# Transposing two sequences' window keys ahead of the last two page tiles, with those tiles' keys in two other PSUM banks

## The chip, the core and the metric

The kernel runs on one core of one Trainium2 chip. The metric is the device time of one execution in microseconds (us); lower is better. Of the kernel before, three runs took 1382.03, 1383.14 and 1384.54 us, so the median is 1383.14 us.

## The reference, cut to what matters

The program is one inference step of a two-layer decoder trunk, for a prompt of 256 tokens and for eight sample sequences of four tokens each, in float32. Each layer mixes a sparse attention over a paged cache, a dilated attention and a gated merge, and ends in an MLP. The change lies in the sparse attention of the eight samples. For each of them the reference gathers eight pages of 128 cached positions and computes three attentions from them and from a window of the last 512 positions:

```python
past = pool[page_table].reshape((dec_b, past_len) + pool.shape[2:])
...
hid = jax.nn.gelu(jnp.einsum('bnchf,cfe->bnche', chunks[:, :-1], w1h[:, 0])
                  + jnp.einsum('bnchf,cfe->bnche', chunks[:, 1:], w1h[:, 1])
                  + pe_term[:, None, :])
cmp = jnp.einsum('bnche,ced->bnchd', hid, w2)
...
ls = jnp.einsum('bhgqd,bhqkld->bhgqkl', qh, kvs[..., 0, :])
...
lw = jnp.einsum('bhgqd,bkhd->bhgqk', qh, kvw[:, :, 0]) + bias_nsa[:, :, t5_bucket(dist_w)]
```

`lc` (not shown), `ls` and `lw` are the scores against compressed blocks, selected page rows and window rows. All keys lie in memory with one position to a row. For scores, TensorE wants the head dimension on the partitions, so each tile of keys has to be transposed first.

## The kernel before, in words

Every instruction is written by hand for its engine, in program order, and semaphores order the engines against each other. The eight samples are handled as two groups of four. Group 0 is finished first; most page tiles of group 1 are transposed during group 0's softmax. This text is about the stretch where group 1 begins (`g == 1`), once in each layer.

A page tile `t` (0 to 31; 16 to 31 belong to group 1) holds 128 positions of one sample. It lands by DMA in one of eight slots of SBUF. Even tiles are issued from SyncE's queue (line 622), odd ones from GpSimd's (line 904). Tiles 30 and 31 land in slots that lie in `yT`, tiles 28 and 29 in slots in `qd`, so the names in the trace tell them apart. For each tile TensorE does two things in `second_tile`. `transposed_keys` makes two transposes of the keys into bank 2 or 3 of PSUM, alternating by `t % 2`; ScalarE copies them to `kt` (`keep_keys`, line 1034) and counts `kt_ev`. Then `transposed_cmp` makes four transposes of `regrouped`, which ScalarE has rearranged from the tile (`regroup`, line 1024), into bank 0 or 1; VectorE copies those to the arena (`keep_cmp`, line 1460) and counts `t_ev`. A tile 32 holds prompt rows and has only the second part. The kernel starts group 1's block with tile `K1_AHEAD` = 24.

After the tiles come the window keys. They are loaded by SyncE (`load_kv(3)`, line 647, four transfers of 256 KB into `kv_ring`), which issues them between tiles 28 and 30. `window_keys(i)` makes four transposes for one sample `i` into bank 2, 3, 0 or 1. ScalarE copies samples 0 and 1 out (line 1127), but only after the last page scores, since the copies go over `kt`; VectorE copies samples 2 and 3 (line 1555). `page_scores(1, 3)` multiplies the last four page tiles with the queries. When all four copies of window keys are done (`kw_a`, `kw_d`), TensorE computes the window scores and goes on to the compression (`compress`), a long run of matmuls on `w_ring`. In the trace all matmuls of the program have the line of one helper, 2012, and all transposes line 2016.

In this order TensorE's work of the stretch was: tile 30, tile 31, tile 32, window keys 0, page scores, window keys 1, 2 and 3, window scores. Three of its waits matter here:

```python
pe.wait_ge(kt_ev.sem, kt_ev.after(l, 16 * g + 15))   # window keys 0: bank 2 was copied out
...
pe.wait_ge(t_ev.sem, t_ev.after(l, 17 * g + 16))     # window keys 2: tile 32's copy has left bank 0
...
pe.wait_ge(kw_d.sem, kw_d.after(l, 2 * g + 2))       # window scores
```

Of the kernel before, what the change touches and what calls it, by code (L numbers as in the profile page):

```python
# [131 lines left out]
K1_AHEAD = 24  # L132
# [24 lines left out]
def kv_landed(k):  # L157

    return 16 * sum(KV_DMAS[k % 2:k + 1:2])
# [91 lines left out]
def build(nc, x_prompt, x_sample, cache_nsa_kv, cache_nsa_win, cache_dil_w128, cache_dil_w512, cache_dil_w2048,  # L251
# [11 lines left out]
    with ExitStack() as ctx:  # L263
# [3 lines left out]
        def sig(name, per_layer, start=0):  # L267
            return Sig(ctx.enter_context(nc.semaphore(name)), per_layer, start)
# [6 lines left out]
        def bank(b, a=0, n=512, p0=0, p1=128):  # L275
            return psum[p0:p1, b * 512 + a:b * 512 + a + n]
# [183 lines left out]
        kt_ev = sig("kt_kept", 32)  # L460
# [15 lines left out]
        dn_y, dn_o, dn_ot = sig("nsa_y_kept", 2), sig("nsa_o_kept", 2), sig("nsa_o_transposed", 2)  # L476
# [4 lines left out]
        kv_rdy = [sig(f"kv_{s}", 16 * sum(KV_DMAS[s::2])) for s in range(2)]  # L481
# [71 lines left out]
        def _(sp):  # L553
# [44 lines left out]
            for l in range(layers):  # L598
# [115 lines left out]
                for _, issue, x in sorted(todo, key=lambda e: e[0]):  # L714
                    issue(x)
# [146 lines left out]
        def half(t):  # L862

            return slice(HALF * t, HALF * t + HALF)

        def z_bank(l, i):

            return ((0, 1, 0, 4), (2, 3, 1, 4))[l][i]

        def kv_after(l, k):  # L870

            return kv_rdy[k % 2].after(l, kv_landed(k))
# [114 lines left out]
        def _(act):  # L987
# [12 lines left out]
            for l in range(layers):  # L1000
# [18 lines left out]
                def regroup(t):  # L1019

                    s = t % PG_SLOTS
                    act.wait_ge(pg_rdy[s].sem, pg_rdy[s].after(l, 32 * (t // 8 + 1) if t < 32 else 144))
                    act.wait_ge(cmpt.sem, cmpt.after(l, max(t - 1, 0)))
                    A.copy(regr[:, t % 2].rearrange("p f (s d) -> p s f d", s=2),  # L1024
                           pg_slot[s][:, :, 0:256].rearrange("p s (f d) -> p s f d", f=4)).then_inc(rg.sem, 1)


                def keep_keys(t, b):

                    g, n = t // 16, t % 16  # L1030
                    act.wait_ge(kst.sem, kst.after(l, t + 1))
                    if n and n % 4 == 0:
                        act.wait_ge(k_scores.sem, k_scores.after(l, 5 * g + n // 4))
                    A.copy(kt4[:, n % 4].rearrange("p (q s) -> p s q", s=2),
                           bank(b, 0, 256).rearrange("p (s q) -> p s q", s=2)).then_inc(kt_ev.sem, 1)
# [83 lines left out]
                for g in range(2):  # L1119
                    for t in range(K1_AHEAD, 32 if g else K1_AHEAD):  # L1120
                        regroup(t + 1)
                        keep_keys(t, 2 + t % 2)
                    for i in range(2):
                        act.wait_ge(wint.sem, wint.after(l, 4 * g + i + 1))
                        if i == 0:
# [882 lines left out]
        def _(pe):  # L2008
# [5 lines left out]
            def tr(out, in_):  # L2014
                n = in_.shape[0]
                return T.transpose(out, in_, ident[0:n, 0:n])  # L2016
# [77 lines left out]
            for l in range(layers):  # L2094
# [26 lines left out]
                def transposed_keys(t, b):  # L2121
                    pe.wait_ge(pg_rdy[t % PG_SLOTS].sem, pg_rdy[t % PG_SLOTS].after(l, 32 * (t // 8 + 1)))
                    for s in range(2):
                        last = tr(bank(b, 128 * s, 128), pg_slot[t % PG_SLOTS][:, s, 256:384])
                    last.then_inc(kst.sem, 1)

                def transposed_cmp(t, b):
                    pe.wait_ge(rg.sem, rg.after(l, t + 1))
                    for f in range(4):
                        last = tr(bank(b, 128 * f, 128), regr[:, t % 2, f])  # L2130
                    last.then_inc(cmpt.sem, 1)
# [137 lines left out]
                def second_tile(t):  # L2269

                    if t >= 18:
                        pe.wait_ge(kt_ev.sem, kt_ev.after(l, t - 1))
                    transposed_keys(t, 2 + t % 2)
                    if t >= 18:
                        pe.wait_ge(t_ev.sem, t_ev.after(l, t - 1))
                    transposed_cmp(t, t % 2)
# [42 lines left out]
                for g in range(2):  # L2319
                    def window_keys(i):  # L2320
                        for m in range(4):
                            last = tr(bank((2, 3, 0, 1)[i], 128 * m, 128), kvring[:, (3 * g) % 2, 512 * i + 128 * m:512 * i + 128 * m + 128])
                        last.then_inc(wint.sem, 1)

                    for t in range(K1_AHEAD, 32 if g else K1_AHEAD):
                        second_tile(t)
                        if t % 4 == 0:
                            page_scores(1, t % 16 // 4 - 1)
                    if g:
                        pe.wait_ge(t_ev.sem, t_ev.after(l, 31))  # L2330
                        transposed_cmp(32, 0)
                    pe.wait_ge(kv_rdy[(3 * g) % 2].sem, kv_after(l, 3 * g))
                    pe.wait_ge(kt_ev.sem, kt_ev.after(l, 16 * g + 15))
                    window_keys(0)
                    page_scores(g, 3)
                    window_keys(1)
                    if g == 0:
                        pe.wait_ge(tm_ev.sem, tm_ev.after(l, 18))
                    pe.wait_ge(t_ev.sem, t_ev.after(l, 17 * g + 16))
# [384 lines left out]
            l = layers - 1  # L2724
# [73 lines left out]
```

## Time and profile before

| What | Value |
|---|---|
| median of three runs | 1383.14 us |
| the profiled execution | 1382.38 us, of it 1380.6 us span |
| TensorE matmul busy | 1302.3 us, 94% of the span |
| VectorE busy | 636.8 us, 46% |
| ScalarE busy | 347.1 us, 25% |
| share of TensorE on the chain that ended last | 87% |
| the stretch in layer 0, layer 1 | about 222 to 232 us, 888 to 898 us of the span |

The profile is of one execution. Its span is the time from the first to the last instruction; 1.78 us of the execution lie around it. A row of a timeline gives the start, the length, the engine, the source line, the operation, what it writes and reads, and in brackets how long its engine had been idle before and what it waited for. Matmuls are pipelined, so one of them lasts longer than the distance to the next.

### The profile page before, as it was taken

How to read it: one execution, taken by the hardware profiler on the slowest of the kernel's cores; microseconds unless marked ns; L12 is line 12 of the kernel's file. 1: busy time of each engine (PE TensorE's matmuls, PEld its weight loads, DVE VectorE, ACT ScalarE, POOL GpSimd, SP SyncE). 2: the span in 40 equal slices, each digit the busy share in tenths (PEclk: the TensorE clock that was granted, in tenths of full speed). 3: DMA queues.
4: the chain of work that ended last, by engine and by line, in shares of the span. 5: the costliest groups of instructions: out<-in, count | busy, mean ns of one | idle time of the engine just before them, and what ended most of it. 6: DMA issues, size and time to landing. Idle time of an engine off the chain costs nothing.

```text
span 1380.6 us, 26989 instructions
## 1 busy us (share of the span) xinstructions
PE 1302.3 (94%) x10506; PEld 1153.6 (84%) x10506; DVE 636.8 (46%) x1430; ACT 347.1 (25%) x988; POOL 159.1 (12%) x268
## 2 busy tenths in 40 slices
PE   7969978999999999999999999799999999999997
PEld 4769766777767999999989987577777699999997
DVE  3445345444422356654155533554444234765435
ACT  1223333344320122200033332523433012210001
POOL 1101354200000100000101124440000010000000
PEclk9989999999999999999999999999999999999999
DMA  9867865786576468984654796666857547799451
GB/s 287 229 181 198 218 206 134 205 279 225 195 230 239 123 210 283 313 290 153 174 159 134 213 223 197 169 197 227 284 172 228 185 143 238 259 287 336 155 181 35
DMA packets 213275, 289.75 MB, mean 210 GB/s; under 512 B 14282, under 2 KB 201884, under 8 KB 211868
## 3 DMA queue, kind: packets, MB, share of 16 engines
q1 hardware_dynamic: 193957, 191.17, 46.4%
q10 hardware_dynamic: 9143, 71.66, 13.9%
q0 software_dynamic: 10048, 25.19, 7.2%
q8 instruction: 84, 1.38, 0.4%
q14 instruction: 43, 0.35, 0.1%
HBM read 278.07 MB, written 72.49 MB: 254 GB/s over the span
## 4 chain that ended last, share of the span: by engine, by line
PE 87%; DMA 4%; DVE 4%; ACT 2%; issue 1%; SPq 1%; ACTq 0%; DVEq 0%
PE psum L2012 79%; PE psum L2016 8%; DMA toep_scratch<-arena 3%; DMA w<-in_cmp_w 1%; DVE pt L1744 1%; DMA pages<-out 0%; DMA yT<-in_cache_nsa_kv 0%; DVE logit L1635 0%; SPq L647 0%; DVE logit L1800 0%; DVE logit L1616 0%; ACT pt L1157 0%; DVE arena L1822 0%; ACT logit L1234 0%; DVE pt L1555 0%
## 5 line engine op out<-in xcount | busy, mean ns | idle before, releaser
L2012 PE MATMUL psum<-arena,w_ring 128*128 128x144 f32 (+4 forms) x3040 | 415.3, 295 | 1.7 <-DVE arena L1824 1.7
L2012 PEld LDWEIGHTS psum<-arena,w_ring 128*128 128x128 f32 x3040 | 395.3, 190 | 14.7 <-issue 3.4
L2012 PE MATMUL psum<-xT,w_ring 128*128 128x288 f32 (+1 forms) x1120 | 235.8, 359 | 3.3 <-ACT kt L1266 3.3
L2012 PEld LDWEIGHTS psum<-xT,w_ring 128*128 128x128 f32 x1120 | 180.4, 191 | 39.6 <-issue 6.7
L2012 PE MATMUL psum<-arena 128*128 128x144 f32 (+4 forms) x1114 | 157.6, 302 | 0.1
L2012 PEld LDWEIGHTS psum<-arena 128*128 128x128 f32 (+2 forms) x1114 | 135.6, 189 | 9.4 <-issue 7.4
L2012 PE MATMUL psum<-pt,w_ring 128*128 128x144 f32 (+2 forms) x432 | 67.5, 298 | 1.5 <-ACT logit L1084 1.1
L2012 PEld LDWEIGHTS psum<-pt,w_ring 128*128 128x128 f32 x432 | 58.1, 190 | 8.8 <-ACT logit L1084 4.7
L1478 DVE TENSOR_TENSOR arena<-w_ring 128x512 f32<-128x512 f32 x48 | 33.2, 691 | 67.6 <-PE psum L2012 58.0
L972 POOL TENSOR_TENSOR arena<-arena 128x144 f32<-128x144 f32 x24 | 11.7, 488 | 418.3 <-DVE arena L1859 417.1
L1744 DVE COPY pt<-psum 128x512 f32<-128x512 f32 x28 | 19.4, 691 | 85.2 <-PE psum L2016 85.2
L2016 PE MATMUL psum<-ident,regrouped 128*128 128x128 f32 x364 | 55.5, 282 | 2.9 <-ACT regrouped L1024 2.7
L1460 DVE COPY arena<-psum 128x512 f32<-128x512 f32 x58 | 39.8, 688 | 34.8 <-PE psum L2016 33.8
L2016 PEld LDWEIGHTS psum<-ident,regrouped 128*128 128x128 f32 x364 | 43.7, 145 | 8.8 <-issue 3.9
L1481 DVE TENSOR_TENSOR w_ring<-w_ring 128x512 f32<-128x512 f32 x70 | 47.9, 684 | 0.0
L2016 PE MATMUL psum<-ident,arena 128*128 128x128 f32 (+3 forms) x222 | 37.1, 287 | 10.1 <-DMA arena<-in_x_sample 7.9
L2012 PE MATMUL psum<-pt,arena 128*64 128x128 f32 (+1 forms) x432 | 42.5, 281 | 4.0 <-DVE pt L1744 3.1
L2012 PEld LDWEIGHTS psum<-pt,arena 128*64 128x64 f32 (+1 forms) x432 | 35.1, 148 | 11.2 <-DVE pt L1744 8.1
L910 POOL DMA_DIRECT2D w_ring<-in_cache_nsa_kv x64 | 38.3, 599 | 40.0 <-issue 40.0
L1363 ACT COPY arena<-psum 128x144 f32<-128x144 f32 x6 | 1.7, 278 | 163.0 <-PE psum L2012 163.0
L910 POOL DMA_DIRECT2D kv_ring<-in_cache_nsa_kv x64 | 38.1, 595 | 37.2 <-issue 37.2
L2016 PE MATMUL psum<-ident,logit 128*128 128x128 f32 (+2 forms) x210 | 34.0, 296 | 8.3 <-DVE logit L1666 7.7
(353 smaller groups left out, 1778.3 us busy)
## 6 DMA issues: line engine op xcount, KB each, us to landing
w_ring<-in_w_ff SPq DMA_DIRECT2D x64, 1024.0 KB, 6.4
w_ring<-in_w_in SPq DMA_DIRECT2D x44, 1024.0 KB, 6.4
out<-in_cache_dil_w ACTq DMA_DIRECT2D x8, 1984.0 KB
w_ring<-in_w_o SPq DMA_DIRECT2D x8, 1024.0 KB, 7.3
out<-in_cache_nsa_win ACTq DMA_DIRECT2D x8, 992.0 KB
pages<-in_cache_nsa_kv POOLq DMA_DIRECT2D x32, 192.0 KB, 4.6
pages<-in_cache_nsa_kv SPq DMA_DIRECT2D x32, 192.0 KB, 5.2
arena<-in_cache_dil_w SPq DMA_DIRECT2D x46, 128.0 KB, 5.3
```

What stands on the lines that cost most here:

```text
L910: pool.dma_start(buf[64 * (m % 2):64 * (m % 2) + 64, 256 * (m // 2):256 * (m // 2) + 256].rearrange("p (s f) -> p s f", s=2), page(b, m)[: ...
L972: P.tensor_tensor(relu[:, 0, half(t)], res[:, 0, half(t)] if c == 1 else relu[:, 0, half(t)], res[:, c, half(t)], ALU.add).then_inc(added. ...
L1363: A.copy(p1_kept, bank(bank_set(q)[0], 0, HALF)).then_inc(p1_ev.sem, 1)
L1460: V.tensor_copy(cmp_cols(t), bank(b).rearrange("p (f n h j) -> p f j h n", f=4, n=8, h=2)).then_inc(t_ev.sem, 1)
L1478: V.tensor_tensor(s1, a21, a22, ALU.add).then_inc(dlink.sem, 1)
L1481: V.tensor_tensor(a21, a11, a21, ALU.subtract)
L1744: V.tensor_copy(pt[:, 6 * (u % 2):6 * (u % 2) + n, :].rearrange("p a b -> p (a b)"), bank(0, 0, 128 * n)).then_inc(pt_d.sem, 1)
L2012: return T.matmul(out, w, x, start=start, stop=stop, **kw)
L2016: return T.transpose(out, in_, ident[0:n, 0:n])
```

## The change

`key_bank` sends the keys of tiles 30 and 31 to banks 6 and 7 in place of 2 and 3, in `keep_keys` and in `transposed_keys`. For group 1, the loop over tiles ends at 29. Then TensorE waits for the window keys' transfers and for tile 29's key copy (`kt_ev` 30), makes window keys 0 and 1 into banks 2 and 3, waits for `dn_y` of group 0 (the last reader of bank 6), and only then does tiles 30 and 31. The window keys 0 and 1 are gone from their old places. Group 0 keeps its order.

```diff
--- before.py
+++ after.py
@@ -863,6 +863,10 @@
 
             return slice(HALF * t, HALF * t + HALF)
 
+        def key_bank(t):
+
+            return 2 + t % 2 + (4 if t >= 30 else 0)
+
         def z_bank(l, i):
 
             return ((0, 1, 0, 4), (2, 3, 1, 4))[l][i]
@@ -1119,7 +1123,7 @@
                 for g in range(2):
                     for t in range(K1_AHEAD, 32 if g else K1_AHEAD):
                         regroup(t + 1)
-                        keep_keys(t, 2 + t % 2)
+                        keep_keys(t, key_bank(t))
                     for i in range(2):
                         act.wait_ge(wint.sem, wint.after(l, 4 * g + i + 1))
                         if i == 0:
@@ -2270,7 +2274,7 @@
 
                     if t >= 18:
                         pe.wait_ge(kt_ev.sem, kt_ev.after(l, t - 1))
-                    transposed_keys(t, 2 + t % 2)
+                    transposed_keys(t, key_bank(t))
                     if t >= 18:
                         pe.wait_ge(t_ev.sem, t_ev.after(l, t - 1))
                     transposed_cmp(t, t % 2)
@@ -2322,18 +2326,28 @@
                             last = tr(bank((2, 3, 0, 1)[i], 128 * m, 128), kvring[:, (3 * g) % 2, 512 * i + 128 * m:512 * i + 128 * m + 128])
                         last.then_inc(wint.sem, 1)
 
-                    for t in range(K1_AHEAD, 32 if g else K1_AHEAD):
+                    for t in range(K1_AHEAD, 30 if g else K1_AHEAD):
                         second_tile(t)
                         if t % 4 == 0:
                             page_scores(1, t % 16 // 4 - 1)
                     if g:
+                        pe.wait_ge(kv_rdy[(3 * g) % 2].sem, kv_after(l, 3 * g))
+                        pe.wait_ge(kt_ev.sem, kt_ev.after(l, 30))
+                        window_keys(0)
+                        window_keys(1)
+                        pe.wait_ge(dn_y.sem, dn_y.after(l, 1))
+                        for t in range(30, 32):
+                            second_tile(t)
+                    if g:
                         pe.wait_ge(t_ev.sem, t_ev.after(l, 31))
                         transposed_cmp(32, 0)
-                    pe.wait_ge(kv_rdy[(3 * g) % 2].sem, kv_after(l, 3 * g))
-                    pe.wait_ge(kt_ev.sem, kt_ev.after(l, 16 * g + 15))
-                    window_keys(0)
+                    if g == 0:
+                        pe.wait_ge(kv_rdy[0].sem, kv_after(l, 0))
+                        pe.wait_ge(kt_ev.sem, kt_ev.after(l, 15))
+                        window_keys(0)
                     page_scores(g, 3)
-                    window_keys(1)
+                    if g == 0:
+                        window_keys(1)
                     if g == 0:
                         pe.wait_ge(tm_ev.sem, tm_ev.after(l, 18))
                     pe.wait_ge(t_ev.sem, t_ev.after(l, 17 * g + 16))
```

The order of TensorE's instructions, in layer 0, from tile 29's `regrouped` transposes to the window scores. `kv_ring` is window keys, `yT` the keys of tiles 30 and 31, `kt,qn` scores. Before:

```order
L2016 MATMUL psum<-ident,regrouped 128x128 x4
L2016 MATMUL psum<-ident,yT 128x128 x2
L2016 MATMUL psum<-ident,regrouped 128x128 x4
L2016 MATMUL psum<-ident,yT 128x128 x2
L2016 MATMUL psum<-ident,regrouped 128x128 x8
L2016 MATMUL psum<-ident,kv_ring 128x128 x4
L2012 MATMUL psum<-kt,qn 32x256 x4
L2016 MATMUL psum<-ident,kv_ring 128x128 x12
```

And now, where the helpers' lines are four further down:

```order
L2020 MATMUL psum<-ident,regrouped 128x128 x4
L2020 MATMUL psum<-ident,kv_ring 128x128 x8
L2020 MATMUL psum<-ident,yT 128x128 x2
L2020 MATMUL psum<-ident,regrouped 128x128 x4
L2020 MATMUL psum<-ident,yT 128x128 x2
L2020 MATMUL psum<-ident,regrouped 128x128 x8
L2016 MATMUL psum<-kt,qn 32x256 x4
L2020 MATMUL psum<-ident,kv_ring 128x128 x8
```

Eight transposes of window keys moved from both sides of the page scores to ahead of tile 30. Nothing was added or dropped.

The same engine at the end of that piece, with the semaphores that its instructions wait for: `tcmp_kept` is `t_ev`, VectorE's copies of `regrouped` transposes; `kt_kept` is `kt_ev`; `kv_1` the window keys' transfers. Before:

```order
L2016 MATMUL psum<-ident,regrouped 128x128 [waits regrouped_done,tcmp_kept]
L2016 MATMUL psum<-ident,regrouped 128x128 x3
L2016 MATMUL psum<-ident,kv_ring 128x128 [waits kt_kept,kv_1]
L2016 MATMUL psum<-ident,kv_ring 128x128 x3
L2012 MATMUL psum<-kt,qn 32x256 [waits kt_kept]
L2012 MATMUL psum<-kt,qn 32x256 x3
L2016 MATMUL psum<-ident,kv_ring 128x128 x4
L2016 MATMUL psum<-ident,kv_ring 128x128 [waits tcmp_kept]
L2016 MATMUL psum<-ident,kv_ring 128x128 x7
```

And now:

```order
L2020 MATMUL psum<-ident,regrouped 128x128 [waits regrouped_done,tcmp_kept]
L2020 MATMUL psum<-ident,regrouped 128x128 x3
L2016 MATMUL psum<-kt,qn 32x256 [waits kt_kept]
L2016 MATMUL psum<-kt,qn 32x256 x3
L2020 MATMUL psum<-ident,kv_ring 128x128 [waits tcmp_kept]
L2020 MATMUL psum<-ident,kv_ring 128x128 x7
```

The page scores follow tile 32 directly, and the wait for tile 32's copy stands directly behind the page scores. The orders of VectorE, ScalarE, GpSimd and SyncE are the same as before.

## Rows read from the trace of the kernel before

**Rows 1.** The page's first part: busy time and share of the span.

```profile
PE 1302.3 (94%) x10506; PEld 1153.6 (84%) x10506; DVE 636.8 (46%) x1430; ACT 347.1 (25%) x988; POOL 159.1 (12%) x268
```

**Rows 2.** Waits of TensorE over the whole span: us in total, times, longest.

```profile
PE psum L2016 <- DMA yT<-in_cache_nsa_kv: 4.7, 2, 2.5
PE psum L2012 <- DVE pt L1555: 4.2, 4, 1.1
```

**Rows 3.** Timeline of TensorE in layer 0: start, length, instruction, idle before.

```profile
222.33 0.60 PE L2016 MATMUL psum<-ident,regrouped 128*128 128x128 f32 x4
225.38 0.41 PE L2016 MATMUL psum<-ident,yT 128*128 128x128 f32 x2 [2.45 <-DMA yT<-in_cache_nsa_kv]
...
227.61 0.63 PE L2016 MATMUL psum<-ident,regrouped 128*128 128x128 f32 x4 [0.16 <-ACT regrouped L1024]
228.07 0.60 PE L2016 MATMUL psum<-ident,kv_ring 128*128 128x128 f32 x4
228.60 0.64 PE L2012 MATMUL psum<-kt,qn 128*32 128x256 f32 x8
229.17 1.53 PE L2016 MATMUL psum<-ident,kv_ring 128*128 128x128 f32 x12
231.74 0.62 PE L2012 MATMUL psum<-kt,qn 128*32 128x512 f32 x2 [1.03 <-DVE pt L1555]
```

**Rows 4.** The same timeline in layer 1.

```profile
888.26 0.60 PE L2016 MATMUL psum<-ident,regrouped 128*128 128x128 f32 x4
891.08 0.41 PE L2016 MATMUL psum<-ident,yT 128*128 128x128 f32 x2 [2.22 <-DMA yT<-in_cache_nsa_kv]
...
893.56 0.63 PE L2016 MATMUL psum<-ident,regrouped 128*128 128x128 f32 x4 [0.42 <-ACT regrouped L1024]
...
895.13 1.53 PE L2016 MATMUL psum<-ident,kv_ring 128*128 128x128 f32 x12
```

**Rows 5.** Chain of waits around the gap: layer 0, then layer 1.

```profile
219.13 6.11 DMA yT<-in_cache_nsa_kv
...
885.88 6.89 DMA pages<-out
```

**Rows 6.** Window keys' transfers in layer 0: issues with first and last start, landing.

```profile
L647 SPq DMA_DIRECT2D kv_ring<-in_cache_nsa_win x4: 383/498/507, 214.9 to 216.4; - x4
...
DMA to landing us min/median/max: 2.9/3.7/5.3
```

**Rows 7.** The same in layer 1.

```profile
L647 SPq DMA_DIRECT2D kv_ring<-in_cache_nsa_win x4: 385/500/514, 880.8 to 882.4; - x4
...
DMA to landing us min/median/max: 2.8/3.7/5.5
```

**Rows 8.** All transfers that line 647 issues in the whole span.

```profile
DMA to landing us min/median/max: 2.8/6.7/11.3
```

**Rows 9.** Timeline of ScalarE in layer 0: tile 29's keys, then window keys 0 and 1.

```profile
222.24 0.40 ACT L1034 COPY kt<-psum 128x256 f32<-128x256 f32 x1 [0.67 <-PE psum L2012]
...
229.37 1.09 ACT L1127 COPY kt<-psum 128x512 f32<-128x512 f32 x2 [1.61 <-PE psum L2012]
```

**Rows 10.** Timeline of VectorE in layer 0: tile 32's copy, then window keys 2 and 3.

```profile
228.28 0.69 DVE L1460 COPY arena<-psum 128x512 f32<-128x512 f32 x1
...
230.30 0.69 DVE L1555 COPY regrouped<-psum 128x512 f32<-128x512 f32 x1 [1.34 <-PE psum L2016]
230.91 0.68 DVE L1555 COPY pt<-psum 128x512 f32<-128x512 f32 x1
```

**Rows 11.** VectorE in layer 1: tile 32's copy.

```profile
894.23 0.69 DVE L1460 COPY arena<-psum 128x512 f32<-128x512 f32 x1 [0.35 <-PE psum L2016]
```

**Rows 12.** ScalarE in layer 1: group 0's output copied from bank 6.

```profile
881.70 0.27 ACT L1216 COPY pt<-psum 128x128 f32<-128x128 f32 x1
```

**Rows 13.** Last issue of group 1's values by GpSimd in layer 0, such transfers' median landing, and the values' matmuls in the chain.

```profile
260.36 0.77 POOL L912 DMA_DIRECT2D kv_ring<-in_cache_nsa_win  x1 [1.23 <-issue]
...
kv_ring<-in_cache_nsa_win POOLq DMA_DIRECT2D x8, 256.0 KB, 6.2
...
272.20 10.29 PE psum L2012 x176
```

## The prediction, written before the changed kernel ran

> **What bounds the kernel now.** I read the busy table first, then TensorE's waits, then the timelines of the stretch that the change touches, and last the chain of waits and the transfers. TensorE is busy 94% of the span [rows 1], so only two things shorten the kernel: less work on TensorE, or less idle time of it. The idle time that this stretch holds is in two lines: 4.7 us in two waits for tile 30's transfer into `yT`, and 4.2 us in four waits for VectorE's copies of window keys, two of the four in group 1 [rows 2]. In layer 0 the reader sees the first one as the 2.45 us before 225.38 and the second one as the 1.03 us before 231.74 [rows 3]; in layer 1 the first is 2.22 us [rows 4]. The chain of waits runs through this place in both layers: a transfer to `yT` in layer 0, the prompt rows for tile 32 (`pages<-out`) in layer 1 [rows 5]. Between the two waits TensorE works nearly without a break, and what it does there stands on the path to the end.
>
> **What the change moves.** Eight transposes per layer leave that busy piece and go in front of the first wait. Their price comes from two rows: twelve such transposes take 1.53 us and four take 0.60 us, so eight more cost 0.93 us, and the distance from one to the next is 0.93 / 8 = 0.116 us [rows 3].
>
> *Do they fit into the gap?* In layer 0 the four transposes of tile 29 start at 222.33 and take four distances (0.46 us), so TensorE is free to issue at 222.8 [rows 3]. The new wait asks for two things. Tile 29's key copy ends at 222.24 + 0.40 = 222.64 [rows 9]. The last of the four window transfers is issued at 216.4 and, if it is the slowest to land, is there at 216.4 + 5.3 = 221.7 [rows 6]. So the eight run from 222.8 to 223.7, and 1.7 us remain before tile 30 starts at 225.38. In layer 1 TensorE is free at 888.7, the transfers are in at 882.4 + 5.5 = 887.9 [rows 7], the eight end at 889.6 and 1.4 us remain before 891.08 [rows 4]. The cost in the new place is nothing, and what hides it is the wait for tile 30. Queued behind the new wait on TensorE is tile 30 itself, for which ScalarE and VectorE wait; if the cover were gone it would cost up to 0.93 us a layer, plus whatever the transfers are late.
>
> The wait for group 0's output copy, which frees bank 6, costs nothing: that copy ends in layer 1 at 881.97, nine microseconds before tile 30 [rows 12]. The banks themselves have the same copies by the same engine behind them, so I cost the change of bank at zero.
>
> *What comes off the path?* Tiles 30, 31 and 32 keep their times, since transfers and ScalarE set them. In layer 0 tile 32's four transposes start at 227.61 [rows 3]. The page scores need four distances plus the step to another shape, which is 228.60 - 228.07 = 0.53 us, and so start at 228.14 in place of 228.60; they take 229.17 - 228.60 = 0.57 us and end their issue at 228.71. Before, window keys 2 started four distances into the row of twelve, at 229.17 + 0.46 = 229.63. If nothing else held them, they would now start at 228.71, 0.92 us earlier.
>
> But something is late next. Window keys 2 go to bank 0, from which VectorE has to copy tile 32 first. That copy starts at 228.28 and ends at 228.97 [rows 10], and nothing in the change makes it earlier. From the end of such a VectorE copy to the TensorE instruction that waited for it, the trace shows 231.74 - (230.91 + 0.68) = 0.15 us [rows 3, 10]. So window keys 2 start at 229.12, which is 0.51 us earlier than 229.63, and the other 0.41 us of the 0.92 us turn into a new wait of TensorE behind the page scores. In layer 1 the same sum is 894.23 + 0.69 + 0.15 = 895.07 against 895.13 + 0.46 = 895.59 [rows 4, 11]: 0.52 us.
>
> Behind that the piece is unchanged: window keys 2 and 3, two VectorE copies, window scores. ScalarE's two copies follow the page scores and are then 0.46 us earlier, ending near 230.0 [rows 9], a microsecond before VectorE's second copy at 231.08; so VectorE still ends last, and the window scores start near 231.23 in layer 0.
>
> *Does the gain reach the end?* The rest of group 1 is computed from these scores on, and what follows is TensorE's run of matmuls. Only what starts at a time of its own could take the gain back. The nearest is the group's values, which GpSimd issues without waiting for this stretch: the last issue is over at 261.13, such a transfer lands in 6.2 us (a median), which makes 267.3, and the values' matmuls start at 272.20 [rows 13]. They would start half a microsecond earlier and still find the data 4 us old.
>
> **Bounds and sum.** The unknown is where window keys 2 start. From one side, a gain of nothing, if the copy of tile 32 or the step to TensorE is later by 0.5 us than in the trace; from the other 0.92 us, if nothing holds them. I take the value of the copy's own row, 0.51 and 0.52 us, since that copy has the same length and the same start before and after. Together 1.03 us, which makes 1381.3 us of the profiled execution's 1382.38 (1380.6 of span and 1.78 around it). The median of the runs shown is 0.76 us above that execution; from it the forecast is 1383.14 - 1.03 = **1382.1 us**. With the ends kept: 1383.14 - 1.84 = 1381.3 to 1383.1 us.
>
> The order of the transfers bears the whole argument. The trace shows the window keys 3.5 us ahead of tile 30 in layer 0 (221.7 against 219.13 + 6.11 = 225.24) [rows 5, 6]; both are issued by SyncE, the window keys first. The Trainium skill (DMA: Bandwidth & Descriptors, section "Two DMAs through the same engine are not ordered") says that within a queue transfers start in order but that nothing promises an end in order. By that rule the lead is a fact of this run and no promise, and at its worst the time would be that of the slower rival below, 1388.5 us; by the row the lead is larger than the change needs, and the sum stays at 1382.1 us.
>
> **Rivals.**
> - *All of it comes off:* the copy of tile 32 is not what ends last, and both layers gain 0.92 us, 1381.3 us. For it speaks that 0.41 us is a small wait, against it that VectorE's copy can't start before tile 32's transposes are done, and the wait is in the program's order.
> - *Nothing comes off:* the freed time turns into waiting, at window keys 2 or later in the group's softmax, 1383.1 us. For it: the new wait already takes 0.41 of 0.92 us, and it sits behind VectorE. Against it: the copy ends 0.66 us before window keys 2 started, and each later wait hangs on these scores.
> - *Slower, by one mechanism:* the window keys land later than tile 30 minus eight transposes, that is after 225.38 - 0.93 = 224.45 in layer 0, 8.1 us after the last issue. Then tile 30, which was the end of the wait, is queued behind them on TensorE. With the longest landing that line 647 shows anywhere, 11.3 us [rows 8], they would be there at 227.7, tile 30 would start at 228.6 in place of 225.38, and a layer would lose 3.2 - 0.5 = 2.7 us: 1388.5 us with both. For it: the fourth transfer already took 5.3 us against 2.9 us for the quickest. Against it: the 11.3 us belong to other transfers, and it would take 2.8 us more than the trace shows.
>
> **How the numbers follow.** Forecast 0.70; all of it 0.10; nothing 0.12; slower by late window keys 0.04; and 0.04 for a larger gain that I can't name. A difference of 0.2%, or 2.8 us, is about what a measurement of this kernel can tell from no change; the runs shown differ by 2.5 us among themselves. All three middle cases lie within it, so the same case holds 0.89, faster 0.06 (the unnamed gain, and a little of the spread of the runs), slower 0.05. The range takes the middle cases, 1381.3 to 1383.1, and about 1 us on either side for the runs' spread: 1380.3 to 1384.2 us.
>
> **What would show it.** Right: the eight `kv_ring` transposes stand in the gap before tile 30 and end more than a microsecond before it; tile 30 still waits for its transfer; the page scores follow tile 32; a new wait of about 0.4 us for VectorE's line 1460 stands behind them; the window scores come 0.5 us earlier after tile 32 than before. Wrong: a wait of TensorE for `kv_ring`'s transfer with tile 30 later behind it; no new wait behind the page scores; or a gain here that is gone again by the group's values at 272 us.

## The result, and the profile after

The forecast of 1382.1 us was wrong, and in its sign. The changed kernel takes 1386.9 us (median of 17 runs, 1383.6 to 1391.72) beside 1384.0 us for the kernel before on the same chip (17 runs, 1382.03 to 1386.44). The ratio is 1.0024, with a 95% interval from 1.0017 to 1.0031. The execution that left the profile is the longest of the 17, 1391.72 us with a span of 1390.1 us, so its total is not the typical one; the order of events in it is.

The page's first part, to compare with [rows 1]:

```profile
PE 1306.7 (94%) x10506; PEld 1157.2 (83%) x10506; DVE 636.4 (46%) x1430; ACT 347.2 (25%) x988; POOL 158.9 (11%) x268
```

The numbers of instructions are the same, and TensorE is busy 4.4 us longer with the same 10506 matmuls. That is a first hint that some of them ran at a lower clock; the granted clock below bears it out.

TensorE's waits after (us in total, times, longest), to compare with [rows 2]:

```profile
PE psum L2020 <- ACT kt L1038: 7.3, 2, 4.1
...
PE psum L2016 <- DVE pt L1559: 4.2, 4, 1.1
```

The wait for `yT`'s transfer, 4.7 us, is gone from the list, and a longer one for ScalarE's key copy (line 1038) stands in its place. VectorE's line is unchanged.

TensorE's timeline in layer 0 after, to compare with [rows 3]:

```profile
224.56 0.60 PE L2020 MATMUL psum<-ident,regrouped 128*128 128x128 f32 x4
229.23 1.94 PE L2020 MATMUL psum<-ident,kv_ring 128*128 128x128 f32 x8 [4.07 <-ACT kt L1038]
230.96 0.63 PE L2020 MATMUL psum<-ident,yT 128*128 128x128 f32 x2
231.39 1.06 PE L2020 MATMUL psum<-ident,regrouped 128*128 128x128 f32 x4
...
233.87 0.64 PE L2016 MATMUL psum<-kt,qn 128*32 128x256 f32 x8
234.72 1.09 PE L2020 MATMUL psum<-ident,kv_ring 128*128 128x128 f32 x8 [0.22 <-DVE arena L1464]
236.85 0.62 PE L2016 MATMUL psum<-kt,qn 128*32 128x512 f32 x2 [1.04 <-DVE pt L1559]
```

The eight `kv_ring` transposes were meant to stand in the gap. They stand behind it, and ahead of tile 30. They also take 1.94 us, where twelve took 1.53 us before. In layer 1, to compare with [rows 4]:

```profile
898.98 1.94 PE L2020 MATMUL psum<-ident,kv_ring 128*128 128x128 f32 x8 [3.24 <-ACT kt L1038]
900.71 0.64 PE L2020 MATMUL psum<-ident,yT 128*128 128x128 f32 x2
...
905.12 1.10 PE L2020 MATMUL psum<-ident,kv_ring 128*128 128x128 f32 x8
907.26 0.62 PE L2016 MATMUL psum<-kt,qn 128*32 128x512 f32 x2 [1.04 <-DVE pt L1559]
```

ScalarE's timeline in layer 0 after says why:

```profile
224.47 0.40 ACT L1038 COPY kt<-psum 128x256 f32<-128x256 f32 x1 [0.67 <-PE psum L2016]
228.19 0.62 ACT L1028 COPY regrouped<-yT 128x512 f32<-128x512 f32 x1 [3.32 <-DMA yT<-in_cache_nsa_kv]
228.71 0.38 ACT L1038 COPY kt<-psum 128x256 f32<-128x256 f32 x1
```

The loop there is `regroup(t + 1)` and then `keep_keys(t)`. Tile 29's key copy is the row at 228.71. It is queued behind the regrouping of tile 30, and that waits for tile 30's own transfer. So the new wait for tile 29's keys is in fact a wait for tile 30. The row at 224.47 is tile 28's copy: its wait is for `L2016`, the scores of the quarter before, for which only each fourth tile's key copy waits (`n % 4 == 0`). The chain of waits after shows the same order, where in [rows 5] TensorE followed the transfer directly:

```profile
221.36 6.80 DMA yT<-in_cache_nsa_kv
228.21 0.50 issue
228.71 0.39 ACT kt L1038
229.09 0.14 issue
229.23 3.23 PE psum L2020 x14
```

And the window keys' transfers, to compare with [rows 6]: issued from 217.1 us on, the last of them landed at 218.6 + 5.3 = 223.9 us at the latest, 5 us before it was used.

```profile
L647 SPq DMA_DIRECT2D kv_ring<-in_cache_nsa_win x4: 380/500/507, 217.1 to 218.6; - x4
...
DMA to landing us min/median/max: 2.8/3.7/5.3
```

Last, the granted clock in layer 0 after (busy time of each engine in each stretch; the number behind POOL's is TensorE's granted clock, 1.00 for 2.4 GHz and 0.50 for 1.2 GHz):

```profile
222.00:225.10 3.10, 3.10 (x28) 2.03 (x26) 2.07 (x3) 2.20 (x6) 1.67 (x3) 1.00 1.04 244
225.10:229.20 4.10, 0.06 (x1) 0.00 (x0) 0.69 (x1) 1.01 (x3) 1.91 (x4) 0.98 0.81 170
229.20:232.50 3.30, 3.27 (x16) 3.30 (x17) 0.01 (x1) 0.79 (x2) 2.33 (x4) 0.50 0.19 65
```

In before, the stretch behind the gap ran at full clock:

```profile
225.30:229.20 3.90, 3.42 (x29) 2.29 (x29) 2.07 (x3) 2.46 (x6) 2.24 (x4) 1.00 0.22 67
```

TensorE was fully busy, then idle for 4.07 us, and its next 3.3 us ran at 1.2 GHz: eight transposes took 230.96 - 229.23 = 1.73 us from their start to the next instruction, 0.22 us each against 0.116 us at full clock.

*Where the 9.5 us between the two profiled spans lie.* TensorE is already 2.2 us late before the first changed instruction (the offset at 217 us is 2.23 us). The stretch in layer 0 adds 2.9 us (2.23 to 5.11 us at the window scores) and the one in layer 1 2.7 us (6.88 to 9.57 us). Of the first, 0.7 us is tile 30's own transfer, 6.80 us long here and 6.11 us in before [rows 5]; nothing shows that the change made it longer. Around 290 us 2.5 us come from a stop of TensorE for no wait that the profile shows, 2.58 us where before waited 1.75 us for ScalarE's line 1266, and from a fall of the clock behind it. The part between there and layer 1's stretch gives 0.75 us back. At most the two stretches, 5.6 us, are the change's; the rest lies where both kernels have the same instructions.

A measure for all runs below is the time from the start of tile 30's regrouping on ScalarE, which waits for tile 30's transfer in every profile here, to the window scores on TensorE. In before it is 231.74 - 225.26 = 6.48 us in layer 0 and 897.69 - 890.97 = 6.72 us in layer 1; after, 236.85 - 228.19 = 8.66 us and 907.26 - 897.94 = 9.32 us.

### The profile page after: what moved, and what is told of

Its sections match the earlier page's. It is cut to its first block, busy times and chain, and to the rows that moved or that the text cites. A ratio compares the mean times of both kernels' runs of the same rounds, so it can differ in the third digit from the quotient of the medians.

```text
span 1390.1 us, 26989 instructions
## 1 busy us (share of the span) xinstructions
PE 1306.7 (94%) x10506; PEld 1157.2 (83%) x10506; DVE 636.4 (46%) x1430; ACT 347.2 (25%) x988; POOL 158.9 (11%) x268
## 4 chain that ended last, share of the span: by engine, by line
PE 87%; DMA 4%; DVE 4%; issue 2%; ACT 2%; SPq 1%; ACTq 0%; DVEq 0%
PE psum L2016 79%; PE psum L2020 8%; DMA toep_scratch<-arena 3%; DMA yT<-in_cache_nsa_kv 1%; DMA w<-in_cmp_w 1%; DVE pt L1748 1%; DVE logit L1639 0%; SPq L647 0%; DVE logit L1804 0%; DVE logit L1620 0%; ACT pt L1161 0%; DVE arena L1826 0%; ACT logit L1238 0%; DVE pt L1559 0%; DVE logit L1635 0%
## 5 line engine op out<-in xcount | busy, mean ns | idle before, releaser
L2016 PE MATMUL psum<-arena,w_ring 128*128 128x144 f32 (+4 forms) x3040 | 415.3, 295 | 1.7 <-DVE arena L1828 1.7
L2016 PEld LDWEIGHTS psum<-arena,w_ring 128*128 128x128 f32 x3040 | 395.3, 190 | 14.7 <-issue 3.4
L2016 PE MATMUL psum<-xT,w_ring 128*128 128x288 f32 (+1 forms) x1120 | 237.3, 361 | 4.1 <-issue 2.6
L2016 PEld LDWEIGHTS psum<-xT,w_ring 128*128 128x128 f32 x1120 | 181.5, 192 | 40.7 <-issue 9.2
L2016 PE MATMUL psum<-arena 128*128 128x144 f32 (+4 forms) x1114 | 157.6, 302 | 0.1
L2016 PEld LDWEIGHTS psum<-arena 128*128 128x128 f32 (+2 forms) x1114 | 135.6, 189 | 9.4 <-issue 7.4
L2016 PE MATMUL psum<-pt,w_ring 128*128 128x144 f32 (+2 forms) x432 | 67.5, 298 | 1.5 <-ACT logit L1088 1.1
L2016 PEld LDWEIGHTS psum<-pt,w_ring 128*128 128x128 f32 x432 | 58.1, 190 | 8.8 <-ACT logit L1088 4.7
L2016 PE MATMUL psum<-pt,arena 128*64 128x128 f32 (+1 forms) x432 | 42.5, 281 | 4.0 <-DVE pt L1748 3.1
L2016 PEld LDWEIGHTS psum<-pt,arena 128*64 128x64 f32 (+1 forms) x432 | 35.1, 148 | 11.2 <-DVE pt L1748 8.1
```

What stands on the lines that cost most here:

```text
L2016: return T.matmul(out, w, x, start=start, stop=stop, **kw)
```

## The experiments

The theories were these. *A, blocked copy:* the wait asks for a copy that stands behind tile 30's regrouping. *B, late transfers:* the rival of the prediction. *C, clock:* the longer idle time lets the granted clock fall, and the work behind it pays. Kernels of the first four runs were timed beside 35 runs of before (median 1383.81 us).

**The order on ScalarE exchanged, in the changed kernel**

```diff
                     for t in range(K1_AHEAD, 32 if g else K1_AHEAD):
+                        if t == 29:
+                            keep_keys(t, key_bank(t))
+                            regroup(t + 1)
+                            continue
                         regroup(t + 1)
                         keep_keys(t, key_bank(t))
```

> The changed kernel, but on ScalarE the copy of tile 29's keys stands ahead of the rearranging of tile 30 (group 1 only). Theory A (the window keys wait for tile 29's key copy, which in ScalarE's program stands behind the rearranging of tile 30, and that waits for tile 30's transfer): with the swap the copy ends about 0.7 us after tile 29's transposes, the eight window transposes stand in the gap ahead of the transfer, and the time is what I had forecast for the change, 1.0 us under the kernel before. Theory B (the window keys' transfers land late, or reading them while transfers run is slow): the swap changes nothing, 2.9 us over the kernel before as with the change. Theory C (the longer idle time drops TensorE's clock, and that alone costs): as A, since the idle time is short again; the profile would show a granted clock of 1.00 in both cases, so this run does not part A from C.

Measured: 1381.42 us (12 runs), ratio 0.9988, 0.9978 to 0.9997. TensorE in layer 0:

```profile
223.51 0.60 PE L2024 MATMUL psum<-ident,regrouped 128*128 128x128 f32 x4
224.25 1.06 PE L2024 MATMUL psum<-ident,kv_ring 128*128 128x128 f32 x8
226.62 0.41 PE L2024 MATMUL psum<-ident,yT 128*128 128x128 f32 x2 [1.31 <-DMA yT<-in_cache_nsa_kv]
...
230.17 1.09 PE L2024 MATMUL psum<-ident,kv_ring 128*128 128x128 f32 x8 [0.22 <-DVE arena L1468]
232.30 0.62 PE L2020 MATMUL psum<-kt,qn 128*32 128x512 f32 x2 [1.04 <-DVE pt L1563]
```

This is the picture that the prediction drew: the eight transposes directly behind tile 29, tile 30 still waiting for its transfer, a small wait for VectorE behind the page scores. The measure is 5.79 and 5.78 us, 0.69 and 0.94 us under before, where 0.51 and 0.52 us were forecast. (Of layer 1's 0.94 us, 0.35 us is tile 32's regrouping, which starts 1.48 us after tile 30's here and 1.83 us after it in before.) Theory A holds; B falls, since no transfer was changed. Nor were the new banks the cause: tiles 30 and 31 still use 6 and 7.

**The same exchange alone, in the kernel before**

```diff
+                        if t == 29:
+                            keep_keys(t, 2 + t % 2)
+                            regroup(t + 1)
+                            continue
```

> The kernel before with the swap on ScalarE alone, no window keys moved. All theories: tile 30's keys go to bank 2 and wait for tile 28's copy only, so nothing waits for the swapped copy; within 0.5 us of the kernel before. If it were faster by as much as the swap in the changed kernel, the swap itself would be the gain.

Measured: 1384.08 us (12 runs), ratio 1.0002, 0.9993 to 1.0011. The exchange gives nothing of its own, so the gain of the run before it is the move's. Its profile shows something else: the measure is 7.52 and 7.22 us, since the clock fell behind the gap in both layers (0.56 and 0.53 over the 3.5 to 3.9 us behind it). TensorE had been idle for 2.86 us in layer 0 and 2.65 us in layer 1. In layer 0 four transposes then took 1.09 us in place of 0.63 us:

```profile
225.39 0.41 PE L2020 MATMUL psum<-ident,yT 128*128 128x128 f32 x2 [2.86 <-DMA yT<-in_cache_nsa_kv]
226.04 1.09 PE L2020 MATMUL psum<-ident,regrouped 128*128 128x128 f32 x4 [0.24 <-ACT regrouped L1024]
```

Yet the median is that of before. So before may pay for such a fall in some of its executions too; its one profile, which stayed at 1.00 there, can't tell.

**The wait alone, in the kernel before**

```diff
                     for t in range(K1_AHEAD, 32 if g else K1_AHEAD):
+                        if t == 30:
+                            pe.wait_ge(kt_ev.sem, kt_ev.after(l, 30))
                         second_tile(t)
```

> The kernel before with one added wait: TensorE waits for tile 29's key copy ahead of tile 30's keys. Nothing is moved. Theory A: tile 30's keys start about 1.07 us after the transfer in place of 0.14 us (0.62 us rearranging, less overlap, 0.38 us copy, and the steps between), of which 0.24 us of waiting for the rearranged tile 30 falls away; the window scores come 0.3 to 0.7 us later per layer, 0.6 to 1.4 us over the kernel before, and more by some tenths where the clock drops. Theory B: the wait costs nothing beyond 0.2 us. Theory C: the loss shows only together with a granted clock of 0.50 behind the gap.

Measured: 1385.53 us (12 runs), ratio 1.0012, 1.0003 to 1.002. TensorE's waits:

```profile
PE psum L2016 <- ACT kt L1034: 6.4, 2, 3.4
```

The wait alone, with nothing moved, makes the kernel 1.7 us slower and shows the same line as the changed kernel. The measure is 8.09 and 7.81 us, at the lower clock, so the wait and the clock are not parted here.

**The move without the wait: window keys in the free banks**

```diff
         def key_bank(t):
-            return 2 + t % 2 + (4 if t >= 30 else 0)
+            return 2 + t % 2
...
-                        A.copy(kwin_t[i], bank(2 + i)).then_inc(kw_a.sem, 1)
+                        A.copy(kwin_t[i], bank((6 if g else 2) + i)).then_inc(kw_a.sem, 1)
...
-                        pe.wait_ge(kt_ev.sem, kt_ev.after(l, 30))
+                        pe.wait_ge(dn_y.sem, dn_y.after(l, 1))
                         window_keys(0)
```

`window_keys` takes banks 6 and 7 likewise, and tiles 30 and 31 keep 2 and 3.

> The changed order on TensorE, but the window keys 0 and 1 go to the banks 6 and 7, which are free, and tiles 30 and 31 keep the banks 2 and 3, so no wait for tile 29's keys is needed ahead of the window keys; ScalarE's order as in the kernel before. Theory A: the window keys run in the gap before the transfer, 0.5 us less per layer, 1.0 us under the kernel before, like the swap. Theory B: 2.9 us over it, as with the change.

Measured: 1381.81 us (12 runs), ratio 0.9984, 0.9974 to 0.9994. ScalarE's order is untouched here; the window keys and the keys of tiles 30 and 31 have changed places in the banks, and with that what TensorE waits for is different. TensorE in layer 0:

```profile
223.70 0.60 PE L2020 MATMUL psum<-ident,regrouped 128*128 128x128 f32 x4
224.14 1.04 PE L2020 MATMUL psum<-ident,kv_ring 128*128 128x128 f32 x8
227.42 0.41 PE L2020 MATMUL psum<-ident,yT 128*128 128x128 f32 x2 [2.24 <-DMA yT<-in_cache_nsa_kv]
```

And its granted clock there:

```profile
227.00:228.00 1.00, 0.41 (x2) 0.20 (x2) 0.00 (x0) 0.69 (x2) 0.60 (x1) 1.00 0.28 86
228.00:230.00 2.00, 1.93 (x10) 1.96 (x11) 0.69 (x1) 1.87 (x5) 1.04 (x2) 0.55 0.20 68
```

The measure is 6.79 us in layer 0, where the clock fell, and 5.94 us in layer 1, where it stayed at 1.00. So a second way around the blocked copy gives the same time, and a fall of the clock costs about 0.85 us of it here.

**TensorE kept at work during the wait, in the changed kernel**

The throw-away matmuls of the next four runs write banks that are overwritten before anything reads them. These runs, and the one at the end with three early groups, are compared with 17 or 23 runs of before (medians 1383.43 and 1384.53 us). What their expectations call "tile 30's key copy" is tile 29's, the 30th count of `kt_ev`.

```diff
+                        pe.wait_ge(dn_y.sem, dn_y.after(l, 1))
+                        for _ in range(6):
+                            mm(bank(6), ident[:, :], nbias[:, 0:512])
                         pe.wait_ge(kt_ev.sem, kt_ev.after(l, 30))
```

> The changed kernel with six 512-column matmuls of data that nothing reads, into the free bank 6, issued by TensorE while it waits for tile 30's key copy (no value of the result depends on them). From the rows: six of about 0.45 us are 2.7 us, less than the 3.2 to 4.1 us that TensorE idles there. If the fall of the granted clock behind that wait is part of the loss: the granted clock stays at 1.00 behind the gap, the time from tile 30's regrouping to the window scores falls from 8.66 and 9.32 us to near 7.3 us, and the kernel is 2.5 to 3.5 us faster than the changed one, about 1384 us. If the wait's head-of-line blocking is the whole of it: the stretch stays at 8.5 us or more and the time near 1387 us.

Measured: 1391.13 us (6 runs), ratio 1.0054, 1.0037 to 1.0072. I had the six at half their length:

```profile
223.51 5.32 PE L2016 MATMUL psum<-nbias,ident 128*128 128x512 f32 x12
228.67 1.04 PE L2020 MATMUL psum<-ident,kv_ring 128*128 128x128 f32 x8
```

They are twelve passes of 0.44 us and outlast the wait: the copy that TensorE waited for ended at 227.57 us, the window keys start at 228.67 us. But the clock stayed at 1.00. The total says nothing yet on C, so the run was made again with half the matmuls.

**The same with three**

```diff
-                        for _ in range(6):
+                        for _ in range(3):
```

> The changed kernel with three 512-column matmuls that nothing reads while TensorE waits for tile 30's key copy. The run with six showed that one of them takes 0.89 us on TensorE (12 passes in 5.32 us) and that the six outlasted the wait by 1.1 and 1.3 us; three take 2.7 us and end inside the wait of 3.2 to 4.1 us. If the fall of the granted clock is most of the loss: the clock stays at 1.00 behind the wait, the time from tile 30's regrouping to the window scores is near 7.0 us in both layers (8.09 and 8.28 us with six, less what they outlasted), against 8.66 and 9.32 us in the changed kernel, and the time is 2.5 to 4 us below the changed kernel's, near 1383.5 us. If the blocked copy is most of it: 8.5 us or more, and 1386 us or more. If more matmuls cost elsewhere in the program (the run with six stood for its instructions 1.3 us near 399 us and again near 1071 us): a stretch of 7.0 us and a time that falls by less than 2.5 us.

Measured: 1387.83 us (11 runs), ratio 1.0018, 1.0006 to 1.0029. TensorE in layer 0:

```profile
222.47 2.74 PE L2016 MATMUL psum<-nbias,ident 128*128 128x512 f32 x6
227.21 1.09 PE L2020 MATMUL psum<-ident,kv_ring 128*128 128x128 f32 x8 [2.00 <-ACT kt L1038]
...
233.36 0.62 PE L2016 MATMUL psum<-kt,qn 128*32 128x512 f32 x2 [1.03 <-DVE pt L1559]
```

And the clock:

```profile
227.20:230.00 2.80, 2.59 (x22) 2.38 (x23) 1.00 (x2) 1.77 (x4) 1.88 (x4) 1.00 0.18 56
```

The matmuls end inside the wait, TensorE still waits 2.00 us for line 1038, and the clock holds. The measure is 7.10 us in both layers. This splits the loss of the two stretches in the profiled execution, if nothing but the clock differs between it and this one: of 8.66 - 6.48 = 2.18 us in layer 0, 7.10 - 6.48 = 0.62 us are the blocked copy, net of what the move gives, and 1.56 us the clock; in layer 1 0.38 us and 2.22 us. The third branch of the expectation came true for the total: the stretches are shorter, but the kernel as a whole is not shown to be faster than the changed one (ratio 1.0018 beside 1.0024). In its profile TensorE stood 1.2 us once, near 400 us, for no wait that the profile shows, and the clock fell to 0.50 from 291 and from 960 us on. Both falls lie at the same place of the program, once in each layer, behind a wait of 2.14 us for ScalarE's line 1270. Before waits 1.75 and 1.53 us there and stays at 1.00; the profile of the changed kernel has this fall in layer 0 (its stop of 2.58 us), and those with six throw-away matmuls and, below, with four have it in layer 1. Why this wait is longer in some executions, and whether the throw-away matmuls make it so, was not settled.

**The free banks with four, and with two, throw-away matmuls**

```diff
                         window_keys(1)
+                        pe.wait_ge(kt_ev.sem, kt_ev.after(l, 29))
+                        for _ in range(4):
+                            mm(bank(2), ident[:, :], nbias[:, 0:512])
```

> The run with keys 0 and 1 in banks 6 and 7 and no wait for tile 30's key copy, with four 512-column matmuls of data that nothing reads behind the early transposes (no value of the result depends on them). If the fall of the clock is the rest of the loss: the granted clock is 1.00 in both layers behind the gap, the stretch to the window scores is 5.8 to 6 us in both, and the time is 0 to 1 us below the 1381.8 us without them. If not: the time is the same, or up to 1 us later where the four outlast the gap (1.8 us of matmuls in 1.3 to 2.2 us of idle time).

> Keys 0 and 1 in banks 6 and 7, no wait for tile 30's key copy, and two 512-column matmuls that nothing reads behind the early transposes: 1.8 us in 1.3 to 2.2 us of idle time. With four (3.6 us) the clock was 1.00 but they held tile 30 up by over a microsecond. If the fall of the clock is what is left to gain there: stretches of 5.8 to 6 us in both layers and 1380 to 1381.5 us against 1381.8 us without them. If matmuls that nothing needs cost elsewhere: the same stretches, and 1382 us or more.

Measured: with four 1384.28 us (12 runs), ratio 1.0004, 0.9996 to 1.0013; with two 1383.19 us (12 runs), 0.9997, 0.9986 to 1.0007. Four last 3.6 us and hold tile 30 up; the measure is 7.01 and 7.53 us. Two fit: TensorE stays at 1.00 in both layers, with 5.89 and 6.42 us (in layer 1 ScalarE waited 0.42 us for tile 32's rows). Yet the median is not below the 1381.8 us without them (timed beside other runs of before; the two intervals overlap). Filling the gap with useless work shows no gain here.

**Three of the four groups early**

If the free banks are the right place, more can move. Window keys 3 also go into the gap, to bank 2, from which VectorE copies them at once; only window keys 2 stay behind the page scores, and one VectorE copy with them. Window keys 2 go to bank 1, so TensorE waits there for the copy of tile 31 and no longer for tile 32's. This run doesn't part that from the moved group.

```diff
+                        pe.wait_ge(dn_y.sem, dn_y.after(l, 1))
+                        pe.wait_ge(kt_ev.sem, kt_ev.after(l, 29))
+                        window_keys(3)
                         window_keys(0)
                         window_keys(1)
+                        pe.wait_ge(kw_d.sem, kw_d.after(l, 3))
                         for t in range(30, 32):
                             second_tile(t)
...
+                        if t == 29:
+                            dve.wait_ge(wint.sem, wint.after(l, 5))
+                            V.tensor_copy(kwin_t[3], bank(2)).then_inc(kw_d.sem, 1)
...
-                    pe.wait_ge(t_ev.sem, t_ev.after(l, 17 * g + 16))
+                    pe.wait_ge(t_ev.sem, t_ev.after(l, 32 if g else 16))
```

> Before, with three of the four window key groups moved into the gap (keys 3 into bank 2 with its VectorE copy there, keys 0 and 1 into banks 6 and 7) and only keys 2 behind the page scores; tile 30 waits for the early VectorE copy. No wait for tile 30's own key copy is in it. Theory of the blocked copy (the move is good, the wait is what lost): one more group of four transposes and one more VectorE copy leave the path, the stretch from tile 30's regrouping to the window scores falls below the 5.8 us of the run with the swapped ScalarE order, and the time is 1380 to 1381.5 us against about 1383.8. Rival (what VectorE's copies cost is given back because VectorE ends last anyway): the stretch stays at 5.8 to 6.8 us and the time at 1381.5 to 1382. If the early VectorE copy holds tile 30 up: an idle of TensorE for L1559 ahead of tile 30, 1384 us or more.

Measured: 1378.95 us (6 runs, 1377.21 to 1380.18) beside 1383.43 us, ratio 0.9964, 0.9951 to 0.9977. It beats both kernels and its expectation. TensorE in layer 0:

```profile
222.21 0.60 PE L2026 MATMUL psum<-ident,regrouped 128*128 128x128 f32 x4
222.67 1.50 PE L2026 MATMUL psum<-ident,kv_ring 128*128 128x128 f32 x12
225.09 0.41 PE L2026 MATMUL psum<-ident,yT 128*128 128x128 f32 x2 [0.92 <-DMA yT<-in_cache_nsa_kv]
...
228.45 0.65 PE L2026 MATMUL psum<-ident,kv_ring 128*128 128x128 f32 x4
229.98 0.62 PE L2022 MATMUL psum<-kt,qn 128*32 128x512 f32 x2 [0.88 <-DVE regrouped L1562]
```

And VectorE's early copy:

```profile
223.46 0.68 DVE L1559 COPY pt<-psum 128x512 f32<-128x512 f32 x1
```

Twelve transposes and one copy lie in the gap, at full clock, and 0.92 us of waiting for the transfer are left. The measure is 5.00 and 5.16 us, 1.48 and 1.56 us under before, 3.0 us together; the median is 4.5 us lower. The other 1.5 us are not explained by these stretches.

## Why the prediction was wrong

**The step that failed** is the one on the new wait: "Tile 29's key copy ends at 222.24 + 0.40 = 222.64 [rows 9]". The row at 222.24 is tile 28's (the heading of rows 9 has it wrong too). Its bracket says that it waited for TensorE's line 2012, the scores, and of the key copies of a group only every fourth waits for scores; tile 28 is one, tile 29 is not. Tile 29's copy in the trace of before is the last of these rows of ScalarE:

```profile
222.24 0.40 ACT L1034 COPY kt<-psum 128x256 f32<-128x256 f32 x1 [0.67 <-PE psum L2012]
225.26 0.62 ACT L1024 COPY regrouped<-yT 128x512 f32<-128x512 f32 x1 [2.63 <-DMA yT<-in_cache_nsa_kv]
225.79 0.38 ACT L1034 COPY kt<-psum 128x256 f32<-128x256 f32 x1
```

It ends at 226.17 us, 0.8 us after tile 30's transposes had started at 225.38 us [rows 3]. With that row, the sum would have come out at a loss: the gap could hide nothing, and the eight transposes would stand on the path ahead of tile 30. They could start at 226.17 + 0.14 = 226.31 us (0.14 us as in the chain of waits after) and end at 227.24 us, so tile 30 would start 1.86 us later; with at most 0.92 us off the path behind it, that is an estimated loss of about 0.9 us in layer 0. In the run with three throw-away matmuls, at full clock, it measured 0.62 us. In the changed kernel TensorE waited 4.07 and 3.24 us for this copy. The text named what is queued behind the waiting instruction on TensorE, but not what is queued ahead of the awaited one on ScalarE.

**"The cost in the new place is nothing"** rested on that step and fell with it; so did "Tiles 30, 31 and 32 keep their times".

**The gain was right in kind**, as the two runs without the block show. In the profiles the exchanged order gives 0.69 and 0.94 us where the sum had 0.51 and 0.52. The 0.41 us that should turn into a wait behind the page scores measure 0.22 us. The medians of the two runs fell by more than the stretches, 2.4 and 2.0 us, with intervals that reach down to 0.4 and 0.8 us. Their runs have a mean granted clock of 0.9890 and 0.9893, where the runs of before beside them have 0.9875, so a part of that may be clock; that is argued, not shown.

**The transfers were right**, and with them the rejection of the slower rival: they were there 4 to 5 us before use. The slower case had the right consequence, tile 30 queued behind transposes that are late, with the wrong cause. It got 0.04 because only the transfers were considered late.

**A term was missing:** the clock. The sum let every instruction keep its duration. In the profiled execution the fall of the clock is 3.8 of the 4.8 us by which the measure grew, by the run with three throw-away matmuls. The Trainium skill ("TensorE: Matmul & The Clock Gate", section "HAM oscillation — how this bites in real kernels") describes this: a wait for data lets the clock fall, and the work behind it starts slow. The trace of after agrees, at 0.50 behind 4.07 us of waiting. The Trainium skill (same page, "Part 4: PE-mode transpose") says that transposes don't bring the full clock, and gives about 275 ns for one in a kernel. In the trace of before one 128x128 float32 transpose of this stretch lasts 0.27 us, which agrees, though they start 0.116 us apart. They ran at 1.00, but the clock stood there before them, so no run here shows whether transposes alone would bring it.

**What stays open** is how the median's 2.9 us split. The profiled execution pays 5.6 us in the two stretches and is the longest of its kernel. The mean granted clock that each run records is 0.9865 over the 17 runs of the changed kernel, and 0.9875 over the 75 runs of before that stand beside these experiments. (1 - 0.9865) x 1387.2 = 18.7 us against (1 - 0.9875) x 1384.1 = 17.3 us of clock are missing from full, by mean times; the difference of 1.4 us would be about half of the loss, the blocked copy the other half. That is an estimate from three-digit clocks, and a weak one: by the same sum the run with three throw-away matmuls (mean clock 0.9886) has 2.9 us less missing than the changed kernel, and takes as long (means 1387.1 and 1387.2 us). The other way round, its stretches put the blocked copy at 0.62 + 0.38 = 1.0 us. The run made to separate the two held the clock in the stretches and lost time elsewhere, so the split stays open. What is shown is that the loss needs the wait: it comes with the wait alone and goes when the wait is lifted in either of two ways.

## What to carry to other kernels

A wait for another engine's copy is a wait for everything that stands ahead of that copy in its engine's program order: find the copy's row by the loop that issues it and by what its bracket waits for, never by its being the nearest of its line. When work is moved into a gap, give it a buffer that no pending copy still has to leave, so that it can start when the gap starts; here two free banks in place of two just written ones turned +2.9 us into -2.0 us. And a gap that grows can cost twice, by its length and by the clock of what follows.

## What was not expected of the hardware

Whether the clock falls behind a gap is not told by the gap's length alone. It stayed at 1.00 behind 2.45 us of idle time [rows 3], and behind 2.00 us in the run with three throw-away matmuls, but fell behind 2.24 us with eight transposes ahead of the gap (free banks) and behind 2.86 us (exchange alone). One fall cost 0.50 us (exchange alone, layer 1, against before) to 2.22 us (after, layer 1, against the run with three throw-away matmuls) of a stretch of 6 to 9 us.

A 128x512 float32 matmul is two passes of 0.44 us on TensorE in these traces, 0.89 us in all.
